# The upper mask of the transposed attention probabilities, moved from a VectorE product to a GpSimd affine select

**Profiler page.** How to read it: one execution, slowest core, us unless ns; L and a number is a source line. 1 busy time by engine, 2 the same in 40 slices (tenths; PEclk the granted TensorE clock), 3 DMA queues, 4 the chain that set the end, 5 groups by cost and what they waited for, 6 DMA issues and landing times.

```text
span 1829.0 us, 32053 instructions; the slowest of 8 cores (1822.7 to 1829.0 us)
## 1 busy us (share of the span) xinstructions
PE 1549.4 (85%) x9224; PEld 763.8 (42%) x9224; DVE 1017.2 (56%) x1712; ACT 763.0 (42%) x1479; POOL 688.9 (38%) x978
## 2 busy tenths in 40 slices
PE   3999999999999999999799667777777777777754
PEld 1454444444444444446444323333343333433332
DVE  2464464644546445464444266667676675757584
ACT  3253242432434324333423245454555545454543
POOL 1321222212222122121222274657383737465643
PEclk9999999999999999999999888889898888889877
DMA  8981103011030110103009442232222222212111
GB/s 175 170 143 52 53 12 104 1 64 52 13 104 1 65 52 15 68 1 114 16 6 161 152 149 77 77 101 70 83 87 92 86 82 84 94 61 77 65 36 46
DMA packets 46274, 135.50 MB, mean 74 GB/s; under 512 B 5160, under 2 KB 14088, under 8 KB 42136
## 3 DMA queue, kind: packets, MB, share of 16 engines
q1 hardware_dynamic: 42072, 107.89, 17.7%
q0 software_dynamic: 3600, 25.17, 8.2%
q10 hardware_dynamic: 432, 0.41, 0.1%
HBM read 106.02 MB, written 51.00 MB: 86 GB/s over the span
## 4 chain that ended last, share of the span: by engine, by line
PE 70%; DVE 11%; issue 10%; POOL 3%; ACT 2%; DMA 2%; DVEq 1%; POOLq 0%; SPq 0%; ACTq 0%
PE ps L531 37%; PE ps L611 12%; PE ps L626 9%; PE ps L709 4%; PE ps L538 4%; DVE mx L1050 2%; DVE ps L1047 2%; DVE attn L853 2%; PE ps L672 2%; PE ps L693 1%; DVE nm L856 1%; DMA h<-x_ext 1%; POOL PL L1251 1%; POOL th L1237 1%; DVE den L1077 1%
## 5 line engine op out<-in xcount | busy, mean ns | idle before, releaser
L531 PE MATMUL ps<-yT,we 128*128 128x512 bf16 (+1 forms) x3456 | 693.7, 362 | 4.4 <-DVE yT L853 2.7
L531 PEld LDWEIGHTS ps<-yT,we 128*128 128x128 bf16 x3456 | 320.7, 98 | 360.8 <-issue 7.9
L626 PE MATMUL ps<-yL,w 128*128 128x512 bf16 (+1 forms) x1096 | 287.6, 412 | 10.9 <-DVE rt L856 9.9
L716 ACT ACTIVATE P<-ps,nm 128x128 bf16<-128x128 f32 x512 | 146.1, 368 | 285.3 <-DVE nm L856 277.1
L611 PE MATMUL ps<-wo,big 128*128 128x512 bf16 x1056 | 235.1, 381 | 5.5 <-DVE big L853 4.6
L693 PE MATMUL ps<-vaug,PU 128*128 128x65 bf16 x512 | 53.1, 203 | 169.6 <-DVE attn L853 129.0
L853 DVE TENSOR_TENSOR h<-ps,h 128x512 f32<-128x512 f32 x130 | 89.3, 687 | 154.7 <-PE ps L611 135.4
L1184 POOL TENSOR_TENSOR big<-SW,SZ 128x512 bf16<-128x512 f32 (+1 forms) x72 | 84.7, 1177 | 218.9 <-DVE SW L853 217.3
L626 PEld LDWEIGHTS ps<-yL,w 128*128 128x128 bf16 x1096 | 109.1, 106 | 132.7 <-issue 48.9
L611 PEld LDWEIGHTS ps<-wo,big 128*128 128x128 bf16 x1056 | 102.5, 98 | 125.7 <-issue 9.9
L856 DVE SCALAR_TENSOR_TENSOR SZ<-SU,cstt,SZ 128x512 f32<-128x512 f32 (+1 forms) x144 | 101.8, 707 | 78.7 <-ACT SZ L716 67.4
(11 more groups left out here) (115 smaller groups left out, 2057.8 us busy)
## 6 DMA issues: line engine op xcount, KB each, us to landing
h<-x_ext SPq DMA_DIRECT2D x33, 512.0 KB, 8.8
h1d<-h SPq DMA_DIRECT2D x32, 512.0 KB, 2.9
h<-h1d SPq DMA_DIRECT2D x32, 512.0 KB, 3.5
out<-h SPq DMA_DIRECT2D x32, 512.0 KB, 2.7
y1d<-y1s SPq DMA_DIRECT2D x33, 256.0 KB, 2.2
yL<-y1d SPq DMA_DIRECT2D x33, 256.0 KB, 3.9
we<-wB POOLq DMA_DIRECT2D x8, 1024.0 KB, 17.5
qd<-qs SPq DMA_DIRECT2D x64, 128.0 KB
```

Of the source, the lines that this page charges most:

```text
L531: r = e.matmul(out=ps[:, b, 0:n], lhsT=wk[:, kc, :], rhs=src(kc), start=kc == 0, stop=kc == 7)
L626: r = e.matmul(out=ps[:, b, 0:n], lhsT=wk[:, kc, :], rhs=src(kc), start=kc == 0, stop=kc == 7)
L716: return e.activation(out=out, in_=in_, func=func, **kw)
```

**Old kernel.**

- median of 3 runs: 1831.53 us (1830.94 to 1839.2)
- the profiled execution: its own time: 1830.55 us
- its span on the slowest core: 1829.0 us (cores: 1822.7 to 1829.0)
- busy: TensorE, VectorE, ScalarE, GpSimd: 1549.4 (85%), 1017.2 (56%), 763.0 (42%), 688.9 us (38%)
- GpSimd in layer 1, 1200 to 1300 us: 57.36 us of 100
- VectorE in the same stretch: 66.27 us of 100
- TensorE in the same stretch: 75.09 us of 100, granted clock 0.88

**Computes.**

```python
def band_mask(nb):
    i = jnp.arange(Q_BLOCK)[:, None]
    j = jnp.arange(2 * Q_BLOCK)[None, :]
    diff = i + Q_BLOCK - j
    band = (diff >= 0) & (diff < WINDOW)
    ...

def sliding_window_gqa_sinks(q, k, v, sinks):
    ...
    scores = jnp.where(mask, scores, -jnp.inf)
    m = jnp.maximum(jnp.max(scores, axis=-1, keepdims=True), sink)
    p = jnp.exp(scores - m)
    denom = jnp.sum(p, axis=-1, keepdims=True) + jnp.exp(sink - m)
    p = (p / denom).astype(v.dtype)
    out = jnp.einsum("bnkgqs,bnskd->bnqkgd", p, vb)
    return out.reshape(b, s, ATTN_WIDTH)

def odd_mixer(...):
    proj = y @ w_in + b_in
    ...
    return (attn * jax.nn.silu(z)) @ w_out + b_out
```

**Modification.**

`PU` is no longer a product of VectorE with a mask, read from PSUM, but an affine select of GpSimd, read from `PF` in SBUF, just ahead of the one that makes `PL`. ScalarE's copy `PF` thus waits for the transposition alone (and for the two selects of the block before), and not for `PU`; the transposition's bank is free when `PF` is done. The lags in `AFTER` that place `pf` and `pl` in their engines' order go from 1.0 to 0.1 and from 2.2 to 1.3. The mask's tile is still made and no longer read.

```diff
-    "pt": [("DVE", "pu", 0.1), ("ACT", "pf", 1.0), ("POOL", "pl", 2.2)],
+    "pt": [("ACT", "pf", 0.1), ("POOL", "pl", 1.3)],
...
-                transposes(("pt", i, j), [("pu", (i, j)), ("pf", (i, j))],
+                transposes(("pt", i, j), [("pf", (i, j))],
...
             if what == "pf":
-                e.wait_ge(*sig["pu"].of((i, j)))
+                e.wait_ge(*mm.of(("pt", i, j)))
                 if i >= 1:
+                    e.wait_ge(*sig["pu"].of((i - 1, j)))
                     e.wait_ge(*sig["pl"].of((i - 1, j)))
...
-            if what == "pu":
-                e.wait_ge(*mm.of(("pt", i, j)))
-                if i >= 1:
-                    e.wait_ge(*mm.of(("pv", i - 1, 2 * j + 1)))
-                tt(PU[:, j, :, :], ps[:, bank_of[("pt", i, j)], :].bitcast(BF16).rearrange("p (h t) -> p h t", h=8),
-                   masku[:].unsqueeze(1).to_broadcast([128, 8, 128]), ALU.mult).then_inc(*sig["pu"].inc((i, j)))
...
                 e.wait_ge(*sig["pf"].of((i, j)))
                 if i >= 1:
                     e.wait_ge(*mm.of(("pv", i - 1, 2 * j + 1)))
+                e.affine_select(out=PU[:, j, :, :], in_=PF[:, j, :, :], pattern=[[0, 8], [-1, 128]], compare_op=ALU.is_gt,
+                                fill=0.0, base=0, channel_multiplier=1).then_inc(*sig["pu"].inc((i, j)))
                 e.affine_select(out=PL[:, j, :, :], in_=PF[:, j, :, :], pattern=[[0, 8], [1, 128]], compare_op=ALU.is_ge,
                                 fill=0.0, base=0, channel_multiplier=-1).then_inc(*sig["pl"].inc((i, j)))
```

More of the change, by code:

```diff
@@ L90 @@
     "ident", "masku", "ropd", "foldV", "whist", "chist", "yTd", "y1d", "scan", "pcor", "pool", "abig", "cu", "v1", "v2",
-    "gz", "resid", "init1", "hbz", "neg", "cmb", "mx", "nm", "dm", "pu", "den", "rcp", "nrm", "gate", "rt", "vd", "kad",
+    "gz", "resid", "init1", "hbz", "neg", "cmb", "mx", "nm", "dm", "den", "rcp", "nrm", "gate", "rt", "vd", "kad",
     "idf", "mtri", "rs0", "rs", "uhead", "utail", "wtail", "chead", "ctail", "bmul", "ka", "kb", "kr", "kcy", "qad",
-    "pl", "bias", "zm", "zg", "fin",
+    "pu", "pl", "bias", "zm", "zg", "fin",
 )
```

**After the run.** The kernel now needs 1.7% more time.

The changed kernel took 1866.05 us (median) against 1831.24 us of the kernel before. One of its executions took 2059.85 us, with cores at a lower granted clock than in the others; such executions are left out from here on, which gives 1865.5 against 1831.2 us: 34.3 us slower. The ratio of the means is 1.0173 with a 95% interval of 1.0142 to 1.0204, which is 26 to 37 us. The forecast was 1844 us with a range of 1822 to 1862 us, so the way was right and the cost was much larger than forecast.

The account below looks back on a forecast made before the run. The prediction took layer 1 to be bound by a chain passing between engines, not by a single one. Its terms, 20 plus 4 minus 11, made about 13 us more, forecasting 1844 us with a range of 1822 to 1862 us.

Parts of the forecast that it names:

- the select goes straight onto the path: Layer 1, where GpSimd was already late for PL: 17 to 20 places with a new 1.09 us select, costing 19 to 22 us.
- The 0.4 us more: Places where PL waited for PF: 0.68 us of PU go and 1.09 us come, some 0.4 us more in each.
- VectorE's relief: Layer 1: 64 products, about 43 us, leave VectorE; a quarter, 11 us, should shorten the norming that TensorE waits for.
- the other way that the prediction named: VectorE's in-order queue holds the 128.1 us, selects hide in GpSimd's idle time: about 1810 us; chance of over 0.5% faster 0.22.
- the load on GpSimd: VectorE's small steps, such as nm, held up beside a busier GpSimd: about 4 us added.

**Why the prediction had the right way and too small a size.**

**The main cause.** The change puts a second GpSimd select of 1.09 us between the copy of the transposed probabilities and the product with the values, at places where GpSimd, not VectorE, was already the engine that TensorE waited for. With the same select made unread behind the one that the product needs, the kernel took 1843.3 us instead of 1865.5: 22.2 of the 34.3 us are the price of waiting for it. TensorE's idle time in layer 1, averaged over the cores, was 202.4 us before, 202.8 us with the select made behind, and 226.8 us in the change. With the select added and VectorE's product kept, the kernel before went from 1831.2 to 1856.4 us, and TensorE's wait for GpSimd rose from 38.2 to 63.9 us.

**Right: the select goes straight onto the path.** The prediction counted 17 to 20 places where the select for PL was the last to arrive, and priced them at 1.09 us each, 19 to 22 us. The chain of waits after the change has some 19 us of the new select, and the run with the select moved behind gives 22.2 us. Read in the timeline, the copy was ready at 1430.17 us and GpSimd came to it at 1434.36 us: in that place a copy made earlier could not help. The 0.4 us more that the prediction named for the other places, where the select waited for the copy, it left out of its sum without a reason; TensorE waited for the select in 18 places after the change and in 20 before, so they did not become new waits of TensorE.

**Wrong: VectorE's relief.** The prediction took 11 us off, a quarter of the 43 us of products, because a freer VectorE would norm sooner and TensorE would wait less. This is the step that failed: the waits did shrink, and no time came of it. With the products gone and no select in their place, the kernel took 1836.6 us, not less than the 1831.2 us before (1825.8 and 1826.4 us as the mean span of all cores). On the profiled cores TensorE's wait for the norming fell from 128.1 to 119.2 us and its idle time in layer 1 by 9.7 us, but its own products took 9.4 us longer, at a mean granted clock of 0.932 instead of 0.941; averaged over all cores the idle time fell by 6.3 us and the products took 4.2 us longer. With this falls the other way that the prediction named too, in which most of the 43 us come off the path. VectorE for its part waited longer for the scores, 97.0 us instead of 42.8. Why the clock was granted lower stays open. With the VectorE steps that GpSimd holds up changed so that it cannot hold them (last section), removing the products lost 1.9 us when two kinds of step were freed and gained 4.7 us when three were, so no large relief shows there either.

**Too low, reason open: the load on GpSimd.** The prediction added 4 us, for small steps of VectorE held longer. With the select made but off the path, against none at all, it was 6.7 us, and 11.2 us as the mean span of all cores. The two small steps together were shorter in that run, but the copies of the keys took 22.6 us longer, so the reason is neither shown nor excluded.

**The sum.** By medians, 5.4 us for taking the products away, 6.7 us for the load and 22.2 us for the wait on the second select make the 34.3 us; by the mean spans of all cores it is 0.6 us gained, 11.2 and 20.9 us, in all 31.5. The forecast had minus 11, plus 4 and plus 20. Either way the relief is the largest part of the miss: 16 of 21 us by medians, 10 of 18.5 us by mean spans.

**Slower products.** In the change TensorE's products took 7.0 us longer in layer 1 than before (541.1 against 534.1 us, mean of the cores), which the prediction did not have. Eight products of a projection or of the output take 1.73 us on the chain where the granted clock is 1.00, the level of 2.4 GHz, and 3.41 us, twice as long, where it is 0.50, the level of 1.2 GHz, as right behind a wait of 3.37 us in the changed kernel with all held steps freed. The second select's place does not explain the 7.0 us: with the select made behind, where TensorE waited 24 us less, the products took no less, 544.3 us. With all held steps freed the change cost 12.4 us in direct waits for the select and some 16 us in slower products; which part of the change slows them there was not measured.

**What was thought and fell.** That the rest of the cost comes from VectorE steps held by GpSimd: with two kinds of step freed the change cost 42.4 us, with three kinds 34.4 us, against 34.3 us in the kernel as it is. How the cost is split between place and load in the freed kernels was not measured.

**What to carry to other kernels.**

Before work is moved from a busy engine to an idle one, count the places where the receiving engine is already the one waited for, and multiply by the whole time of the new instruction; a low busy share (38% here) says nothing of this. Credit the giving engine's relief only with what lies on the chain of waits, and check it by a run that takes the work away and puts nothing in its place: here VectorE waited longer elsewhere, and the time that TensorE no longer waited it lost in slower products. Where the new work must run on the slower engine, see whether something can be found that TensorE does not need at once; the run that made the select off the path leaves out the mask, so it shows a price and no remedy. Compare the granted clock and the mean time of TensorE's products beside its waits: they moved by as much as some of the waits did.

**What the runs showed of the hardware that was not expected.**

A VectorE instruction of four columns whose two inputs lie in SBUF takes 0.16 us at its shortest and up to 2.32 us when GpSimd is at work (3.41 us after the change): in the kernel before, the 67 of 128 that took over 0.25 us all end together with an instruction of GpSimd, within 0.09 us. With one of the two inputs moved to PSUM each took 160 to 164 ns. The tensor_scalar that copies the keys was held too (two copies together 3.60 and 5.25 us, 0.47 us each at their shortest), while the reductions put in the place of `dm` and of the copies took 169 to 172 ns and 674 to 686 ns throughout. Together these three kinds of step cost the kernel before 61.6 us of 1831.3 (with dm and the key mask simplified), of which moving nm's input and simplifying dm gave 42.7 us. The Trainium skill, page "SBUF — State Buffer", section "SBUF: two separate sides", calls the port pair that the two engines share an exclusive lock, held for a whole instruction; these traces agree, with 2.00 us beside 0.16 us for a step that ends with GpSimd's addition. For who tunes this kernel that is the larger find: its price, 61.6 us, was nearly twice that of the change, 34.3 us.
